# Whole-contraction weight panels in two arena slots for tile 0's gate stage and the modulation projection, with the two gate projections made adjacent

## The edit

Four things change. A load may take two neighbouring slots (4 MB), and if it would begin in slot 3 that slot is skipped. `mod_unit` takes the whole contraction of a column block in one such load, in setup too, so there are half as many units and half the rate per tick. In tile 0's gate stage the w_in projections take their whole contraction in one such load. The g_pool projection is issued ahead of the w_conv_out projection, in both tiles. With it the layout in HBM changes for every load of over 16 chunks of the contraction: it is now two blocks of 16 chunks, so that the 256-column panels of w_in are read as two pieces per partition (8 KB each on arrival) where they were one of 16 KB; the pieces of the 512-column panels stay 16 KB. The bytes and the matmuls are the same.

```diff
--- before.py
+++ after.py
@@ -17,7 +17,7 @@
 
 
 class Cfg:
-    def __init__(self, D=4096, F=11008, S=8192, ncores=8, KP=16, NS=4):
+    def __init__(self, D=4096, F=11008, S=8192, ncores=8, KP=16, NS=4, SLOT=16384):
         self.D, self.F, self.S, self.NCORES, self.KP, self.NS = D, F, S, ncores, KP, NS
         self.KC = D // 128
         self.CW = D // 2
@@ -34,7 +34,7 @@
         self.DW = min(D, 2048)
         self.NV = 14 * self.KC
         self.NVB = (self.NV + 127) // 128
-        self.SLOT = 16384
+        self.SLOT = SLOT
         self.MC = 6 * self.KC
         assert self.KC % KP == 0 and (self.CC % KP == 0 or self.CC <= KP)
 
@@ -158,21 +158,30 @@
 
 class WRef:
 
-    def __init__(self, name, flat_ap, numel):
-        self.name, self.flat, self.numel = name, flat_ap, numel
+    def __init__(self, name, flat_ap, numel, kp):
+        self.name, self.flat, self.numel, self.kp = name, flat_ap, numel, kp
         self.offs = {}
         self.order = []
         self.next = 0
 
-    def panel(self, r0, nk, c0, ncols):
-        key = (r0, nk, c0, ncols)
+    def _one(self, key):
         if key not in self.offs:
+            r0, nk, c0, ncols = key
             self.offs[key] = self.next
             self.order.append(key)
             self.next += 128 * nk * ncols
             assert self.next <= self.numel, (self.name, key, self.next, self.numel)
-        o = self.offs[key]
-        return self.flat[o:o + 128 * nk * ncols].rearrange("(p e) -> p e", p=128)
+        return self.offs[key]
+
+    def panel(self, r0, nk, c0, ncols):
+        if nk > self.kp and nk % self.kp == 0:
+            nb = nk // self.kp
+            offs = [self._one((r0 + b * self.kp, self.kp, c0, ncols)) for b in range(nb)]
+            n1 = 128 * self.kp * ncols
+            assert all(offs[b] == offs[0] + b * n1 for b in range(nb)), (self.name, r0, nk, c0, ncols, offs)
+            return self.flat[offs[0]:offs[0] + nb * n1].rearrange("(b p e) -> p b e", b=nb, p=128), nb
+        o = self._one((r0, nk, c0, ncols))
+        return self.flat[o:o + 128 * nk * ncols].rearrange("(p e) -> p e", p=128), 1
 
 
 class View:
@@ -214,6 +223,7 @@
         self.evac_i = 0
         self.stg_i = 0
         self.mod_pending = []
+        self.wide = False
         self.mod_rate = 0.0
         self.mod_acc = 0.0
 
@@ -230,7 +240,7 @@
         self.hm_d = inp("hm", [128, c.NT])
         self.icnt_d = inp("icnt", [128, c.NT * 4 * 16])
         def winp(name, numel):
-            return WRef(name, inp(name, [numel]), numel)
+            return WRef(name, inp(name, [numel]), numel, c.KP)
 
         self.w_ada = winp("w_ada", D * 6 * D)
         self.w_in = winp("w_in", D * 4 * D)
@@ -346,13 +356,19 @@
 
     def load_panel(self, dram2d, r0, nk, c0, ncols):
         c = self.cfg
-        assert nk * ncols * 2 <= c.SLOT
+        assert nk * ncols * 2 <= 2 * c.SLOT
+        nsl = 1 if nk * ncols * 2 <= c.SLOT else 2
         s = self.panel_i % c.NS
-        self.panel_i += 1
+        if nsl == 2 and s == c.NS - 1:
+            self.panel_i += 1
+            s = 0
+        self.panel_i += nsl
         v = View(self.arena, self.W_off + s * c.SLOT, BF16, nk, ncols)
-        src = dram2d.panel(r0, nk, c0, ncols)
+        src, nb = dram2d.panel(r0, nk, c0, ncols)
         dst = v.cs(0, nk)
         v2 = self.arena[:, v.off:v.off + nk * ncols * 2].bitcast(BF16)
+        if nb > 1:
+            v2 = v2.rearrange("p (b e) -> p b e", b=nb)
         self.S.add("pool", lambda e, o=v2, i=src: e.dma_start(out=o, in_=i),
                    writes=[dst], dma="w%d" % s)
         return v
@@ -412,6 +428,8 @@
 
     def proj(self, wd, k0, nk_total, col0, nch, src, pieces, kp=None):
         c = self.cfg
+        if kp is None and self.wide and nk_total == c.KC and nch == 4:
+            kp = c.KC
         KP = min(c.KP if kp is None else kp, nk_total)
         banks = [[self.bank() for _ in pieces] for _ in range(nch)]
         for half in range(nk_total // KP):
@@ -426,14 +444,13 @@
                 self.mod_tick()
         return banks
 
-    def mod_unit(self, col0, ncols, half):
-        c = self.cfg
-        pan = self.load_panel(self.w_ada, half * c.KP, c.KP, col0, ncols)
+    def mod_unit(self, col0, ncols):
+        c = self.cfg
+        pan = self.load_panel(self.w_ada, 0, c.KC, col0, ncols)
         for j in range(ncols // 128):
             col = col0 // 128 + j
-            for kc in range(c.KP):
-                kg = half * c.KP + kc
-                self.mm(self.pacc(self.mb, col, col + 1), pan.c(kc, j * 128, (j + 1) * 128),
+            for kg in range(c.KC):
+                self.mm(self.pacc(self.mb, col, col + 1), pan.c(kg, j * 128, (j + 1) * 128),
                         self.csb.c(0, kg, kg + 1), False, False, skip_group_check=True)
 
     def mod_tick(self, flush=False):
@@ -544,8 +561,7 @@
         col0 = 0
         while col0 < 6 * c.D:
             ncols = min(512, 6 * c.D - col0)
-            for half in range(KC // c.KP):
-                units.append((col0, ncols, half))
+            units.append((col0, ncols))
             col0 += ncols
         first = [u for u in units if u[0] < 2 * c.D]
         self.mod_pending = [u for u in units if u[0] >= 2 * c.D]
@@ -645,16 +661,17 @@
                         mc = g * c.CPG + e_
                         self.act(self.MX.c(mc), self.pacc(b), AF.Copy, scale=self.colcol(CV_PS + mc))
 
+        self.wide = (t == 0)
         for cg in range(c.D // 512):
             bgc = self.proj(self.w_in, 0, KC, 4 * c.CW + cg * 512, 4, self.H, own)
             for j in range(4):
                 self.act(self.sgA.c(j), self.pacc(bgc[j][0]), AF.Sigmoid, bias=self.colcol(CV_BGC + cg * 4 + j))
+            bgp = self.proj(self.w_in, 0, KC, 4 * c.CW + c.D + cg * 512, 4, self.H, own)
+            for j in range(4):
+                self.act(self.sgB.c(j), self.pacc(bgp[j][0]), AF.Sigmoid, bias=self.colcol(CV_BGP + cg * 4 + j))
             byc = self.proj(self.w_conv_out, 0, CC, cg * 512, 4, self.Z, [(0, TT)])
             for j in range(4):
                 self.tt(self.sgA.c(j), self.sgA.c(j), self.pacc(byc[j][0]), ALU.mult)
-            bgp = self.proj(self.w_in, 0, KC, 4 * c.CW + c.D + cg * 512, 4, self.H, own)
-            for j in range(4):
-                self.act(self.sgB.c(j), self.pacc(bgp[j][0]), AF.Sigmoid, bias=self.colcol(CV_BGP + cg * 4 + j))
             byp = self.proj(self.w_pool_out, 0, CC, cg * 512, 4, self.MX, [(0, TT)])
             for j in range(4):
                 self.tt(self.sgB.c(j), self.sgB.c(j), self.pacc(byp[j][0]), ALU.mult)
```

## The computation

```python
def reference(x, c, w_ada, b_ada, ...):
    cs = jax.nn.silu(c)
    for l in range(DEPTH):
        mod = jnp.einsum('bd,dm->bm', cs, w_ada[l]) + b_ada[l]          # (1, 4096) x (4096, 24576)
        shift1, scale1, gate1, shift2, scale2, gate2 = jnp.split(mod, N_MOD, axis=-1)
        h = modulate(rms_norm(x, norm1_gain[l]), shift1, scale1)
        y = hybrid_mixer(h, ...)
        x = x + gate1[:, None, :] * y
        h = modulate(rms_norm(x, norm2_gain[l]), shift2, scale2)
        x = x + gate2[:, None, :] * swiglu_ffn(h, w_gate_up[l], w_down[l])
    return rms_norm(x, final_norm_gain)

def hybrid_mixer(h, w_in, ...):
    proj = jnp.einsum('bsd,dn->bsn', h, w_in)                           # 4096 x 16384
    gate_b, gate_c, v, p, g_conv, g_pool = jnp.split(proj, splits, axis=-1)
    y_conv = jnp.einsum('bsc,cd->bsd', gate_b * causal_short_conv(gate_c * v, conv_w), w_conv_out)
    ...
    y_pool = jnp.einsum('bsc,cd->bsd', mixed, w_pool_out)
    merged = jax.nn.sigmoid(g_conv + gb_conv) * y_conv + jax.nn.sigmoid(g_pool + gb_pool) * y_pool
    return jnp.einsum('bsd,de->bse', merged, w_o)
```

## Baseline

| what | value |
|---|---|
| median of 2 runs | 8087.72 us |
| the two runs | 7970.73 and 8204.69 us |
| the profiled execution, slowest core's span | 7986.97 us, 7985.4 us |
| PE busy | 6861.3 us (86%) |
| DVE, ACT, POOL busy | 22%, 7%, 4% |
| weight queue (q0) | 1149.28 MB in 80640 packets, 84.6% of 16 engines' span |
| chain that ended last | PE 74%, DMA 20% (w_in 13%, w_ada 5%) |

### Profiler output for the unedited kernel

The page is one execution under the profiler, slowest core; times in us unless marked ns, Lnnn a source line. Parts: engine busy times, 40 slices in busy tenths (PEclk is TensorE's granted clock), DMA queues, the critical chain, the costliest instruction groups (busy, mean ns, idle before and its releaser), DMA issues.

```text
span 7985.4 us, 92480 instructions; the slowest of 8 cores (7957.7 to 7985.4 us)
## 1 busy us (share of the span) xinstructions
PE 6861.3 (86%) x39236; PEld 3491.7 (44%) x39236; DVE 1781.9 (22%) x2580; ACT 530.6 (7%) x759; POOL 295.8 (4%) x564
## 2 busy tenths in 40 slices
PE   2146667778889899999999589999988999999997
PEld 2134445333344344444444357644443444444443
DVE  0010001000011332323323321210112233232334
ACT  1010000000000200000000210100002000000001
POOL 0000000000000000000000000000000000000000
PEclk7567778888899899999999789999998999999998
DMA  7999999999989699999998568789976888888884
GB/s 139 171 159 170 171 172 172 173 172 173 173 165 154 112 152 152 152 152 151 152 152 137 139 106 140 141 152 153 160 152 115 151 153 152 152 151 151 153 152 97
DMA packets 89042, 1206.44 MB, mean 151 GB/s; under 512 B 9984, under 2 KB 10752, under 8 KB 11776
## 3 DMA queue, kind: packets, MB, share of 16 engines
q0 software_dynamic: 80640, 1149.28, 84.6%
q1 hardware_dynamic: 8000, 51.25, 1.8%
HBM read 2332.95 MB, written 16.78 MB: 294 GB/s over the span
## 4 chain that ended last, share of the span: by engine, by line
PE 74%; DMA 20%; ACT 2%; DVE 2%; issue 1%; DVEq 0%; ACTq 0%; SPq 0%; POOLq 0%
PE ps L361 73%; DMA arena<-w_in 13%; DMA arena<-w_ada 5%; ACT arena L379 2%; DMA arena<-xs 2%; DVE arena L382 1%; DVE arena L392 1%; PE ps L475 1%; DMA y<-arena 0%; DVE arena L497 0%; DMA arena<-hm 0%; DVE arena L411 0%; DVEq L151 0%; ACTq L151 0%; ACT arena L409 0%
## 5 line engine op out<-in xcount | busy, mean ns | idle before, releaser
L361 PE MATMUL ps<-arena 128*128 128x512 bf16 (+2 forms) x38400 | 6710.4, 334 | 926.3 <-DMA arena<-w_ada 340.2
L361 PEld LDWEIGHTS ps<-arena 128*128 128x128 bf16 x38400 | 3365.4, 99 | 4269.3 <-issue 1171.6
L382 DVE TENSOR_TENSOR arena<-arena,ps 128x512 bf16<-128x512 f32 (+2 forms) x396 | 255.7, 646 | 4521.3 <-PE ps L361 4516.8
L392 DVE SCALAR_TENSOR_TENSOR arena<-ps,arena 128x512 f32<-128x512 f32 x1472 | 1096.0, 751 | 580.5 <-PE ps L361 481.3
L379 ACT ACTIVATE arena<-ps 128x512 f32<-128x512 f32 x172 | 102.7, 597 | 3389.3 <-PE ps L361 3389.3
L379 ACT ACTIVATE arena<-arena 128x528 bf16<-128x528 f32 (+4 forms) x177 | 195.6, 1115 | 985.5 <-PE ps L361 526.9
L382 DVE TENSOR_TENSOR arena<-arena 128x16 f32<-128x16 f32 (+6 forms) x336 | 199.1, 599 | 97.4 <-ACT arena L379 62.1
L475 PE MATMUL ps<-arena 128*128 128x128 f32 (+1 forms) x576 | 95.5, 340 | 145.5 <-DMA arena<-xs 144.9
L379 ACT ACTIVATE arena<-ps,arena 128x512 f32<-128x512 f32 (+2 forms) x168 | 114.6, 682 | 1472.1 <-PE ps L361 1468.0
L409 ACT COPY arena<-ps 128x264 f32<-128x264 f32 (+2 forms) x232 | 105.1, 459 | 1538.1 <-PE ps L361 1229.7
L356 POOL DMA_DIRECT2D arena<-w_gate_up x176 | 92.9, 528 | 2359.1 <-PE ps L361 2327.2
(11 more groups left out here) (14 smaller groups left out, 53.7 us busy)
## 6 DMA issues: line engine op xcount, KB each, us to landing
arena<-w_gate_up POOLq DMA_DIRECT2D x168, 2048.0 KB, 16.1
arena<-w_in POOLq DMA_DIRECT2D x128, 2048.0 KB, 21.6
arena<-w_ada POOLq DMA_DIRECT2D x96, 2048.0 KB, 38.9
arena<-w_down POOLq DMA_DIRECT2D x84, 2048.0 KB, 16.3
arena<-w_o POOLq DMA_DIRECT2D x32, 2048.0 KB, 16.7
arena<-xs SPq DMA_DIRECT2D x32, 1024.0 KB, 6.7
arena<-w_conv_out POOLq DMA_DIRECT2D x16, 2048.0 KB, 20.9
arena<-w_pool_out POOLq DMA_DIRECT2D x16, 2048.0 KB, 18.2
```

The lines of the kernel that those rows point to most:

```text
L361: self.S.add("pe", lambda e, o=out.ap, l=lhsT.ap, r=rhs.ap: e.matmul(o, l, r, start=start, stop=stop, **kw), reads=[lhsT, rhs], writes=[out])
L382: self.S.add("dve", lambda e, o=out.ap, x=a.ap, y=b.ap: e.tensor_tensor(o, x, y, op), reads=[a, b], writes=[out])
L392: self.S.add("dve", lambda e, o=out.ap, x=in0.ap, y=in1.ap: e.scalar_tensor_tensor(o, x, sc, y, op0, op1), reads=rd, writes=[out])
```

## A guess before measuring

The weight queue was taken to set the pace in tile 0's mixer and setup. From 7975 us, 70 for gate-stage holes and 5 for smaller pieces gave 8050; the forecast was 8045 us, range 7955 to 8135.

## Timing with the edit

Slower: a run takes 1.7% more time than it did.

The changed kernel took 8121.59 us in the median of its runs (8100.34 the lowest). In some runs of either kernel the cores of one die show a lower granted clock and take longer; the ratio is taken from the other runs. It is 1.0174 times the kernel before, with an interval of 1.0131 to 1.0218: slower by 1.7%, and the interval leaves open whether it is over 2%. The profiled execution took 8126.38 us (before: 7986.97), and its slowest core is core 0 with a span of 8124.8 us.

The account below looks back on a forecast made before the run.

Parts of the forecast that it names:

- no gain from the larger load: Tile 0's mixer and setup: the weight queue is already full at 172 to 173 GB/s, so larger loads only open holes.
- the holes of the first six groups: Tile 0's gate stage, groups carrying w_ada: 4.9 us of hole plus about 4 restarting, twice per group; 70 us after cover.
- a rough deduction: Gate stage of tile 0: one-slot loads in between cover part of the holes, lowering about 100 us to 70.
- the count of twelve: Gate stage of tile 0: two holes per column group in the six groups or so that carry w_ada.
- the end of the gate stage: Tile 0 behind 2163 us: PE's own time, 155 us without a wait, expected to stay unchanged.
- setup and the conv and pool stages: Ahead of tile 0's gate stage: double w_ada loads open no hole; the 8 KB pieces add perhaps 5 us.
- the sum against the number it was measured by: Whole kernel: from 7975 the terms sum to 8050 us; the forecast was set at 8045.

## Review

### Why the prediction had the mechanism and too small a sum

**Main cause.** The kernel is slower because, in tile 0's gate stage, a weight panel now takes half the arena and both its slots are free again only when PE has all but finished with the whole of it. A load that needs them is issued late, the weight queue runs empty meanwhile, and PE then stands and waits. Over the 8 cores the stage took 899 us before, 1002 after, 900 with every load back in one slot, and 1000 with the double panels kept but moved by two 2 MB loads. So it is how long the slots are held and how they are shared out, not the size of a transfer, the size of its pieces or the order of the projections. With only the gate projections double and w_ada in single slots, which makes the slots collide more often, the stage took 1096 us. The granted clock from 1480 to 2250 us fell from 0.89 to 0.83 with the waits, but that is not the cause: 128 matmuls of a gate panel took 29.6 us where they took 29.3.

**Right: no gain from the larger load.** The prediction said that the queue in tile 0 was already full and that a larger transfer could only open holes. Before, the DMA engines were busy all the time at 173 GB/s from 1480 to 2250 us; after, 0.89 of the time at 154 GB/s. The Trainium skill, "SBUF — State Buffer", in "The DMA setup-cost knee", advises to "coalesce into the largest single transfer you can", since each transfer pays a fixed cost. By that rule 4 MB loads should have been the better ones. The traces don't agree where the queue is never empty: 2 MB loads back to back ran at 172 to 173 GB/s, and splitting the double loads in two changed the gate stage by 2 us.

**Near in the sum, wrong in the count: the holes of the first six groups.** The prediction said that each of the two gate panels of a column group leaves a hole in the queue, 4.9 us of waiting for the panel and about 4 of restarting, twice per group, and took off what one-slot loads cover: about 70 us over the six groups that it took to carry w_ada. Measured over the 8 cores these groups grew by 82 us, from 715.6 to 797.3. But the first four have only one long hole each and grew by 8 to 12 us, and the fifth and sixth, where w_ada stands between the two gate panels, have two and grew by 15 and 25. The price of one hole was about right: the long ones kept the queue empty for 10 to 13 us on core 0 and 7 to 10 on core 1. That half the holes in four of the six groups, with a rough deduction from the count of twelve, come near the right sum is in part luck.

**Wrong: the end of the gate stage.** The prediction took the 155 us that PE ran without a wait at the end of the stage as PE's own time and left it alone. That was the main term that was missing: the last two groups grew by 21 us, 19 of them in the seventh, which carries a w_ada panel as well, and whose two gate panels share their slots. PE ran without a wait there because four single panels could be ahead of it; of double ones at most two fit. After, on core 0, PE waited 25.15 and 2.20 us in that stretch, where before it had no wait (the first line's wait of 7.32 us has its like before, 6.94):

```profile
2258.94 33.59 PE L377 MATMUL ps<-arena 128*128 128x512 bf16 x256 [7.32 <-DMA arena<-w_in]
2317.67 57.62 PE L377 MATMUL ps<-arena 128*128 128x512 bf16 x256 [25.15 <-DMA arena<-w_in]
2377.49 83.04 PE L377 MATMUL ps<-arena 128*128 128x512 bf16 x384 [2.20 <-DMA arena<-w_in]
```

A stretch in which both limits are close (on core 0 the kernel before had PE busy 159 of 166 us there, and the DMA engines busy throughout) is not safe because one of them has no wait in it.

**Wrong: setup and the conv and pool stages.** The prediction gave them 5 us, for the smaller pieces, and said that double w_ada loads cost nothing there. They grew by 18 in the mean. The runs bound this without settling it: with w_ada in single slots the two stretches together took 3 and 10 us more than before, with w_ada double 10, 18 and 29. From 700 to 1300 us the mean rate of the 8 cores was 172.6 GB/s before, 171.3 and 171.8 with w_ada in single slots, and 169.5, 169.5 and 169.6 with w_ada double, the last of these with no weight transfer over 2 MB. So the smaller pieces cost a few us at most, double w_ada panels perhaps 10 more, and the size of a transfer is not why. There is one profile of each kernel, so part of this may be variation between runs, and no run here separates the skipped slots from the later start of each double load.

**Wrong: the sum against the number it was measured by.** The terms gave 75 us over 7975, a time of 8050, and the forecast was then set at 8045. Measured in the means, it was 82 us for the 70 of the first six groups, 21 for the nothing of the last two, and 18 for the 5 ahead of the stage: 122 us, and 139 on the slowest core, since the cores also drifted apart. The time itself, 8121.59, lies inside the stated range of 7955 to 8135, because that range was wide; but the central value lay below the median of the two runs before (8087.72, between 7970.73 and 8204.69), so that the number forecast read as a small gain while its text told of a loss.

### What to carry to other kernels

When a stage is limited by its loads, count the buffer in units that are released at once: for each load find which earlier panel held its slots, and compare that panel's time of use with the time of the transfers in between. If it is longer, the queue runs empty (here for up to 13 us at a time, 8 to 12 us of a column group's time where it happened once), however large or small the transfers are. Do this to the end of the stage, also where the other engine seems to set the pace, since its freedom from waits may rest on the very depth of buffer that is being taken away; and where sizes are mixed in one ring, write down the slot numbers, for a single load of the wrong parity can make each double load wait for the last.

### What the runs showed of the hardware

A full weight queue on all 8 cores moved 173 GB/s of bf16 into each core with transfers of 2 MB (1480 to 2150 us of the kernel before). In the conv and pool stages pieces of 16 KB per partition ran at a mean of 172.6 GB/s and pieces of 8 KB at 171.3. A 4 MB load into an empty queue landed 27.6 to 29.6 us after its issue, where 24.4 would be its share at the full rate; so 3 to 5 us of a restart were seen, close to the 4 that were estimated. PE came out of stands of 27 us with 128 matmuls in 29.6 us, about what they took before (29.3).

Two neighbouring cores seem to share what feeds them. In the changed kernel's trace, in steps of 2 us from 1480 to 2280 us in which core 0's DMA engines were busy all the time, it moved 224 GB/s on average while core 1's queue stood empty and 181 while that was busy; while one of the cores 2 to 7 stood empty instead, it moved 177 to 196. Core 1 shows the same towards core 0 (226 against 185) and core 2 towards core 3 (223 against 181). This is read from coincidence in time alone, and no run tested it.
